# Softplus of a stick-breaking attention rewritten as max(z, 0) + log(1 + exp(-|z|)), with its PSUM read-out moved to VectorE

**Trace summary.** One profiled execution on the slowest core, in us unless ns is written; L12 is line 12 of the kernel. 1 busy time (PEld: TensorE's weight loads), 2 busy tenths in 40 slices (PEclk: granted clock), 3 DMA queues, 4 the chain that ended last, 5 costly groups with the idle time before them and its releaser, 6 DMA issues.

```text
span 3093.8 us, 48301 instructions
## 1 busy us (share of the span) xinstructions
PE 2799.0 (90%) x20209; PEld 1553.6 (50%) x20438; DVE 1456.9 (47%) x2420; ACT 1165.5 (38%) x2091; POOL 1056.7 (34%) x935
## 2 busy tenths in 40 slices
PE   7889997898997989999888998879999999997997
PEld 3554464574444644445545444544444676763443
DVE  8851603214994533131477564463347554545222
ACT  4222323335783354232577432222225222324321
POOL 3212311111120037623577424567422211322651
PEclk9899997998998999999999999789999999998999
DMA  3633110120131145313000111212112112116322
GB/s 134 121 83 116 49 45 23 40 76 21 45 103 38 59 178 165 111 54 109 19 25 22 71 45 48 68 55 92 48 65 75 63 32 88 37 40 224 113 99 82
DMA packets 122458, 230.56 MB, mean 75 GB/s; under 512 B 15936, under 2 KB 37056, under 8 KB 122240
## 3 DMA queue, kind: packets, MB, share of 16 engines
q1 hardware_dynamic: 101504, 189.70, 19.3%
q10 hardware_dynamic: 20736, 37.76, 3.3%
HBM read 162.79 MB, written 63.44 MB: 73 GB/s over the span
## 4 chain that ended last, share of the span: by engine, by line
PE 56%; DVE 6%; ACT 5%; POOL 3%; issue 2%; DMA 0%; SPq 0%; DVEq 0%; POOLq 0%; ACTq 0%
PE bank L600 39%; PE bank L603 1%; PE bank L2937 1%; PE bank L1927 1%; PE bank L2930 1%; DVE arena L2336 1%; DVE arena L2344 1%; PE bank L2489 1%; PE bank L1909 1%; ACT arena L2315 1%; PE bank L2499 1%; PE bank L2920 1%; POOL arena L2744 1%; PE bank L560 1%; DVE arena L3539 1%
## 5 line engine op out<-in xcount | busy, mean ns | idle before, releaser
L600 PE MATMUL bank<-arena 128*128 128x512 bf16 (+1 forms) x7804 | 1775.7, 384 | 70.9 <-ACT arena L657 16.4
L600 PEld LDWEIGHTS bank<-arena 128*128 128x128 bf16 (+2 forms) x8016 | 784.4, 99 | 1028.0 <-issue 94.2
L631 POOL TENSOR_TENSOR arena<-arena 128x512 bf16<-128x512 f32 (+2 forms) x364 | 485.1, 1355 | 1125.7 <-ACT arena L622 1125.4
L657 ACT ACTIVATE arena<-bank 128x512 f32<-128x512 f32 x144 | 85.4, 593 | 489.3 <-PE bank L600 481.5
L622 ACT ACTIVATE arena<-arena 128x512 bf16<-128x512 f32 (+2 forms) x364 | 204.7, 613 | 3.5 <-DMA arena<-in_dense 3.2
L603 PE MATMUL bank<-arena 128*128 128x256 bf16 (+1 forms) x1152 | 121.8, 269 | 0.0
L2336 DVE TENSOR_SCALAR arena<-arena 128x512 f32<-128x512 f32 x72 | 55.9, 803 | 139.6 <-ACT arena L2301 139.2
L603 PEld LDWEIGHTS bank<-arena 128*128 128x128 bf16 x1152 | 110.4, 98 | 11.3
L852 DVE SCALAR_TENSOR_TENSOR arena<-arena,bank 128x512 f32<-128x512 f32 x80 | 54.5, 685 | 128.9 <-PE bank L600 106.5
L882 POOL TENSOR_TENSOR arena<-arena 128x512 f32<-128x512 f32 x64 | 80.9, 1266 | 61.5 <-DVE arena L850 45.4
L1460 DVE TENSOR_TENSOR arena<-arena 128x16 f32<-128x16 f32 (+9 forms) x182 | 98.6, 542 | 6.4
(11 more groups left out here) (401 smaller groups left out, 3828.4 us busy)
## 6 DMA issues: line engine op xcount, KB each, us to landing
arena<-in_dense SPq DMA_DIRECT2D x356, 256.0 KB, 3.0
gates_first<-arena ACTq DMA_DIRECT2D x72, 256.0 KB, 2.0
arena<-gates_first SPq DMA_DIRECT2D x36, 512.0 KB, 5.1
gates_second<-arena ACTq DMA_DIRECT2D x72, 256.0 KB, 2.1
arena<-gates_second SPq DMA_DIRECT2D x36, 512.0 KB, 4.4
arena<-in_xT SPq DMA_DIRECT2D x16, 512.0 KB, 4.8
y_first<-arena SPq DMA_DIRECT2D x2, 2048.0 KB, 8.4
arena<-y_first SPq DMA_DIRECT2D x8, 512.0 KB, 6.3
```

The lines of the kernel that those rows point to most:

```text
L600: op = e.matmul(out, w[:, a, own, u.m0:u.m0 + u.mw], k.operand(u.src, b, kk, u.n), start=kk + n == 0, stop=kk == u.kt - 1 and n == 2)
L631: e.tensor_tensor(w[:, 1, ks, :], k.staged(t, half), w[:, 0, ks, :], ALU.subtract).then_inc(*k.up("weight_low", i, half))
L657: e.activation(k.gate_out[:, slot, :], ps, ACT.Copy).then_inc(*done)
```

**Starting point.**

| what | value |
|---|---|
| median of 3 runs | 3093.03 us (3085.4 to 3094.66) |
| profiled execution: its own time / its span | 3095.07 us / 3093.8 us |
| mean granted PE clock, share of full speed | 0.955 |
| PE busy | 2799.0 us (90%) |
| DVE busy | 1456.9 us (47%) |
| ACT busy | 1165.5 us (38%) |
| POOL busy | 1056.7 us (34%) |

**Reference program.**

```python
def stick_breaking_attention(q, k, v):          # 8 heads of 64, 1024 tokens
    ...
    for i in range(s // SB_BLOCK):              # blocks of 128 queries
        ...
        z = jnp.einsum('bqhd,bkhd->bhqk', qb, kb).astype(jnp.float32) * scale
        ...
        log_beta = jax.nn.log_sigmoid(z)
        log_keep = jnp.where(mask, jax.nn.log_sigmoid(-z), 0.0)
        after = lax.cumsum(log_keep, axis=3, reverse=True) - log_keep
        att = jnp.where(mask, jnp.exp(log_beta + after), 0.0)
        outs.append(jnp.einsum('bhqk,bkhd->bqhd', att.astype(v.dtype), vb))
```

**Modification.** ACT no longer copies the logits out of PSUM: DVE does, into the same f32 tile, and frees the bank. ACT takes |z| of that tile, exp(-|z|) and log(1 + ...) one after another. The cap at 30 is gone. The last step on DVE is max(z, 0) + log in one `scalar_tensor_tensor` where it was a `tensor_tensor` maximum. PE, POOL and part 3 keep their instructions.

```diff
 def pe_stick(k, e):
-            views = two_banks(k, e, ("s_z", n), ("s_scalar", "z", n))
+            views = two_banks(k, e, ("s_z", n), ("s_vector", "z", n))
 def act_stick(k, e):
         if 1 in steps:
             n = steps[1]
             for par in PARS:
-                if n >= 4:
-                    e.wait_ge(*k.at("s_vector", "A", n - 4, par))
-                e.wait_ge(*k.at("s_tensor", "z", n, par))
-                e.activation(s.z[:, n % 4, par], k.bank("s_z", n, par), ACT.Copy).then_inc(*k.up("s_scalar", "z", n, par))
+                lg = s.lg[:, n % 2, par]
+                if n >= 2:
+                    e.wait_ge(*k.at("s_vector", "sp", n - 2, par))
+                e.wait_ge(*k.at("s_vector", "z", n, par))
+                e.activation(lg, s.z[:, n % 4, par], ACT.Abs).then_inc(*k.up("s_scalar", "abs", n, par))
             for par in PARS:
                 lg = s.lg[:, n % 2, par]
-                e.wait_ge(*k.at("s_vector", "capped", n, par))
-                e.activation(lg, lg, ACT.Exp).then_inc(*k.up("s_scalar", "exp", n, par))
+                e.wait_ge(*k.at("s_scalar", "abs", n, par))
+                e.activation(lg, lg, ACT.Exp, scale=-1.0).then_inc(*k.up("s_scalar", "exp", n, par))
 def dve_stick(k, e):
         if 1 in steps:
             n = steps[1]
             for par in PARS:
-                if n >= 2:
-                    e.wait_ge(*k.at("s_vector", "sp", n - 2, par))
-                e.wait_ge(*k.at("s_scalar", "z", n, par))
-                e.tensor_scalar(s.lg[:, n % 2, par], s.z[:, n % 4, par], STICK_CAP, None, ALU.min).then_inc(
-                    *k.up("s_vector", "capped", n, par))
+                if n >= 4:
+                    e.wait_ge(*k.at("s_vector", "A", n - 4, par))
+                e.wait_ge(*k.at("s_tensor", "z", n, par))
+                e.tensor_copy(s.z[:, n % 4, par], k.bank("s_z", n, par)).then_inc(*k.up("s_vector", "z", n, par))
         if 2 in steps:
...
-                e.tensor_tensor(s.sp[:, n % 2, par], s.z[:, n % 4, par], s.lg[:, n % 2, par], ALU.max).then_inc(
-                    *k.up("s_vector", "sp", n, par))
+                e.scalar_tensor_tensor(out=s.sp[:, n % 2, par], in0=s.z[:, n % 4, par], scalar=0.0, in1=s.lg[:, n % 2, par],
+                                       op0=ALU.max, op1=ALU.add).then_inc(*k.up("s_vector", "sp", n, par))
```

More of the change, by code:

```diff
@@ L2228 @@
 STICK_STEPS = [40 * (i + 1) // len(STICK_ROUNDS) - 40 * i // len(STICK_ROUNDS) for i in range(len(STICK_ROUNDS))]
-STICK_CAP = 30.0
 PARS = range(2)
```

**Forecast.** With the ScalarE-VectorE loop cut, TensorE was to bound the mixer at 5.6 us a round: at most 0.6 us off 6.2, 36 times, about 22 us. Keeping two thirds, 14 us, for GpSimd's waits gave 3079 us, between 3066 and 3092.

**Outcome.** New time over old: 0.993, so faster.

| | before | after |
|---|---|---|
| median | 3090.49 us (3085.4 to 3094.66, 4 runs) | 3069.03 us (3067.87 to 3070.86, 4 runs) |
| profiled execution: its own time / span | 3095.07 / 3093.8 us | 3068.4 / 3067.2 us |
| first to last softplus start of the mixer (cap before, copy after) | 217.8 us | 199.5 us |
| first logits matmul to the next stage's first transpose | 266.6 us | 247.0 us |
| mean granted PE clock | 0.955 | 0.958 |

The ratio is 0.993 (95% interval 0.9916 to 0.9944): 0.7% faster, 21.5 us by the medians. Over the 35 rounds between the first and the last softplus start, a round takes 5.70 us where it took 6.22.

The account below looks back on a forecast made before the run.

Parts of the forecast that it names:

- A loop of 6.0 us sets the round of 6.2 us: Mixer before: copy, caps, maxima, subtraction, exponentials and next copy between ScalarE and VectorE total 6.0 us of a 6.2 us round.
- VectorE and ScalarE get no more work: Mixer after the change: neither engine gets more instructions, and both need about 5 us a round.
- the 1.4 to 1.5 us foreseen: Mixer, VectorE: claimed time of its new pair of operations, from the 0.61 us subtraction and 1.27 us caps.
- TensorE becomes the limit at 5.6 us a round: Mixer after: TensorE's work sets the round, 5.8 us, about 4.7 in eight rounds without second sum, 5.6 on average.
- the 5 us that the prediction gave VectorE and ScalarE: Mixer after: about 5 us a round needed by each of these two engines once the loop is cut.
- the 5.8 us foreseen: TensorE's mixer round with second sum: about 1.1 us each for logits, values and two sums, 1.46 for the dense step.
- GpSimd still holds TensorE up, a part of these waits goes, and so two thirds of 22 us, 14 us, are kept: Mixer: GpSimd's split and diagonal masks still delay TensorE, 17.9 us before, only part going; about 14 us gained.
- The 22 us: Mixer: upper bound of the gain, at most 0.6 us of 6.2 off a round, 36 times.
- the rival that these waits stay: Mixer: TensorE's waits on GpSimd stay and the time is unchanged; within 0.3% had chance 0.23.
- If the absolute value needed another table, two loads a round would cost over 40 us: ScalarE in the mixer: two table loads a round, over 7 us, about 3140 us; slower had chance 0.09.
- 3079 us, 3066 to 3092: Whole kernel: forecast time and range; faster by over 0.3% had chance 0.68.

**Why the prediction was right, and where its size was short.**

The main cause: the change breaks a loop between ScalarE and VectorE that was closed inside every round of the mixer. Before, VectorE could not cap the logits until ScalarE had copied them out of PSUM in the same round, then made its two maxima and its subtraction, and ScalarE's last exponentials waited for that subtraction before the next copy. Of the chain of waits through the stage before (1500 to 1716 us), 58% lay on these five groups of operations, and 11% on ScalarE's exponential and logarithm between them. Now VectorE reads logits that TensorE made a round earlier. A round fell from 6.22 to 5.70 us, and the stage, from its first logits to the next stage's first transpose, from 266.6 to 247.0 us. With the new placement but the old capped formula the kernel took 3067.1 us; with the new formula in the old placement 3091.3 us, as before (3089.6). With one wait added to the changed kernel that closes a loop of about the old length, a round took 6.17 us again and the stage 265.5 us, though the whole kernel only went back to 3081.7 us.

- *A loop of 6.0 us sets the round of 6.2 us.* Right in the main. Taking 128 matmuls from TensorE left the old kernel at 3088.2 us, ratio 0.9997; its stage became 2.8 us shorter (263.8 us), so TensorE had a small part in the pace: its groups make up the chain between 1561 and 1573 us.
- *VectorE and ScalarE get no more work.* Right. VectorE's PSUM copy takes 681 ns, 1.28 us a pair in the timeline, a little under the 1.4 to 1.5 us foreseen; its fused max and add took 988 ns on average, near the 1.1 us foreseen. ScalarE's absolute value costs 624 ns where its copy cost 588.
- *TensorE becomes the limit at 5.6 us a round.* The path was right, the size was luck. The measured round is 5.70 us, the chain after goes through TensorE's groups and GpSimd's split, and taking the same 128 matmuls from the changed kernel made its stage 7.7 us shorter (and the kernel 13.5 us faster, to 3055.5 us). The round then stopped at 5.49 us, with GpSimd's split and masks on the chain, and not at the 5 us that the prediction gave VectorE and ScalarE. But where nothing holds TensorE up, a round with a second sum takes 5.25 us and not the 5.8 us foreseen, as the chain of the changed kernel shows from one start of the matmuls with v to the next:

```profile
1580.09 1.02 PE bank L2250 x16
...
1585.33 1.02 PE bank L2250 x16
```

  The prediction added up the groups' times of the timeline, and these overlap: the dense step is listed with 1.46 us, but the next group starts 1.29 us after it. The chain of the kernel before had such rounds too (starts at 1565.22 and 1570.47 us). With 0.86 us less in the eight rounds without a second sum, TensorE's own work is 5.06 us a round, an estimate from these rows; its idle time in the changed kernel, 25.1 us or 0.7 us a round, brings the round near the measured one.
- *GpSimd still holds TensorE up, a part of these waits goes, and so two thirds of 22 us, 14 us, are kept.* Both sizes were off, in opposite directions. The 22 us were too low a bound: from 6.22 to 5.06 us a round it is 42 us over 36 rounds, by the estimate above. And less than two thirds of that was kept, 19.6 us in the stage. TensorE's wait for the split did not shrink at all (17.9 us before, 18.3 after), so the rival that these waits stay was right about the waits, but not that the time stays with them. What went were other waits of TensorE: for the subtraction ahead of the second sum, 6.3 us before and no row after, and ahead of the matmuls with v, for GpSimd's masks and ScalarE's exponentials, 9.5 us to 5.2 (us in total, times, longest; first before, then after):

```profile
PE bank L2283 <- DVE arena L2352: 6.3, 4, 2.4
PE bank L2251 <- POOL arena L2367: 5.5, 7, 0.8
PE bank L2251 <- ACT arena L2315: 4.0, 6, 1.0
```

```profile
PE bank L2250 <- ACT arena L2315: 2.7, 7, 0.4
PE bank L2250 <- POOL arena L2367: 2.5, 5, 1.5
```

  In all TensorE's idle time in the stage fell by 10.8 us.
- *The clock was not in the sum.* TensorE's busy time for nearly the same matmuls fell by 7.2 us besides. Nine of some 1,480 fewer in the window make about 1.1 us of it, an estimate from their mean of 0.12 us; for the rest, TensorE ran at half clock for less of the stage: a granted clock of 0.96 before, 0.99 after. How much of this lay on the path before was not tried; the old loop did not pass through TensorE. Five-microsecond stretches of the kernel before show what came first (stretch, its length, busy us and count of TensorE, its weight loads, VectorE, ScalarE and GpSimd, granted TensorE clock, DMA share, GB/s):

```profile
1505.00:1510.00 5.00, 0.38 (x1) 0.11 (x2) 4.30 (x5) 3.28 (x7) 4.76 (x5) 0.85 0.00 0
1510.00:1515.00 5.00, 4.60 (x18) 2.12 (x20) 0.69 (x1) 2.19 (x4) 2.94 (x6) 0.50 0.00 0
```

```profile
1550.00:1555.00 5.00, 2.32 (x10) 0.71 (x8) 5.00 (x6) 2.31 (x5) 3.21 (x3) 1.00 0.27 82
1555.00:1560.00 5.00, 4.14 (x30) 2.86 (x32) 3.23 (x5) 4.22 (x8) 4.14 (x6) 0.63 0.07 25
```

  TensorE was busy for 0.38 us of five, and in the next five the clock stood at 0.50, the lower level of 1.2 GHz; in the second pair it was busy for 2.32 us, and 0.63 followed. In the changed kernel the first dip is shallower (0.86 and 0.80 from 1505 to 1515 us) and the second is gone: all its stretches from 1540 to 1580 us show 1.00.
- *If the absolute value needed another table, two loads a round would cost over 40 us.* This did not happen: the mixer has one table load, ahead of its first round, of 1283 ns, as before. The Trainium skill, "ScalarE: Activation LUTs", section "Table sets: the hidden batching unit", says that cheap functions such as abs are in every set; the trace agrees.
- *3079 us, 3066 to 3092.* 3069.03 us is in the range; the gain was 21.5 us, half as much again as the 14 us of the likeliest case, and it came so near because the bound and the part kept of it missed in opposite directions. Of the 26.6 us between the two profiled spans, 19.6 lie in the stage.

What stays open: the 7.0 us that lie between the two profiled spans outside the stage. The RWKV stage, whose instructions the change doesn't touch, took 351.8 us before and 346.2 us after, from the first to the last weight load of line 2920. Part of it are four gaps of TensorE on line 3009, within runs of matmuls and with no releaser that the profile shows: 7.4 us in sum before, 3.9 us after. The other two programs with the old placement have 7.1 and 7.2 us there, the other three with the new one 3.3 to 4.4. But each program has one profile, and in all three with the old placement the profiled execution took 4.6 to 6.5 us more than the median of its kernel, while in three of the four with the new one it took less than the median. So the gaps may belong to those executions and not to the placement; no run here tells the two apart, and by the medians only 1.9 us of the 21.5 us are left beside the 19.6 of the stage.

The kernel with the added wait leaves more open: it stays 8 us under the kernel before by the medians, although its own stage is only 1.1 us shorter. Its profiled span is 15.8 us under that of the kernel before: 5.5 us of this lie ahead of the stage, 1.1 in it, 3.5 between it and the RWKV stage, and 5.7 in the RWKV stage (346.1 us). What makes these stretches shorter was not found.

**What to carry to other kernels.**

When a stage runs in rounds and no engine is full, write down for each engine what it waits for in the same round and what from an earlier one; the sum along the same-round edges that lead back to the start is a candidate for the pace (here 6.0 us of 6.2). Giving the first read of a result to an engine that needs nothing else from that round can break the loop at little cost in work, as it did here. Then work out the floor of every other engine, as the gain ends there: here at TensorE and GpSimd together. Take an engine's floor from start to start in a round in which it waits for nothing (5.25 us here), and not from the sum of its groups' times (5.8 us).

**What the runs showed of the hardware.**

How much VectorE's times for an operation on a 128 x 512 f32 tile spread went with where its operands lay. Of the changed kernel (ns: min/median/max, then first and last start):

```profile
L2337 DVE COPY arena<-bank x72: 674/681/692, 1496.9 to 1696.4; 128x512 f32<-128x512 f32 x72
...
L2344 DVE SCALAR_TENSOR_TENSOR arena<-arena x72: 677/847/1654, 1500.7 to 1700.6; 128x512 f32<-128x512 f32 x72
```

And of the kernel before, the cap:

```profile
L2336 DVE TENSOR_SCALAR arena<-arena x72: 411/826/1412, 1498.4 to 1716.2; 128x512 f32<-128x512 f32 x72
```

The copy from PSUM never took over 692 ns, and the subtraction of a PSUM operand from one in SBUF (L2352) 673 to 690. The sum of two SBUF tiles took 677 ns at best and up to 1654, and the cap with one SBUF operand 411 at best and up to 1412, in a stage in which GpSimd is busy for 161.5 of 215 us (162.9 of 197 us after). The Trainium skill, "SBUF — State Buffer", section "Who interferes with whom", says that a VectorE operation with two SBUF inputs contends with a GpSimd one that reads SBUF, and one in a two-port mode with GpSimd, where whichever issues first holds the shared ports to its end; an operation with at most one SBUF input outside these modes does not contend. The spread of the rows agrees with it; no run here took GpSimd's work away, so the cause itself was not shown. The cap, fastest of the three at its best, had a median of 826 ns, and the slower-looking PSUM copy that replaced it, with 681 ns, was no dearer.
